# A streaming encoder layer on eight cores: norms of past tokens from squares of transposed tiles, summed by products beside the gates

## The chip, the cores and the metric

The kernel runs on the eight cores of one Trainium2 chip. Each core owns 128 of the 1024 tokens and computes what it needs of the tokens before them on its own; the cores don't exchange data. The time is the device time of the slowest core, in microseconds. A core has a matrix engine (TensorE, PE in the profile; its weight loads are PEld), a vector engine (VectorE, DVE), an engine for functions of one input (ScalarE, ACT), GpSimd (POOL) and SyncE (SP), which issues most of the DMA transfers. They run side by side and wait for each other by semaphores.

## What is computed

One layer: an RMS norm, a combined projection, two mixers (windowed attention, and an mLSTM matrix memory with input and forget gates), an output projection, and a gated convolutional feed-forward. What matters here is the norm in front of the projection, and the tensors that are made of it for the past:

```python
h = rmsnorm(x, norm1_g[l])          # x * rsqrt(mean(x*x) + EPS) * g
z = h @ w_in + b_in                 # all projections in one
aq, ak, av, mq, mk, mv, mo, mi, mf = jnp.split(z, idx, axis=-1)
mqk = jax.nn.silu(causal_dwconv(jnp.concatenate([mq, mk], axis=-1), w_qk_conv, b_qk_conv))
# mlstm_chunkwise: state C = sum over past tokens of weight(mi, mf) * k * v, then q @ C
```

A core computes the mLSTM state over all past tokens from their norms, keys and gates (`mk`, `mi`, `mf`), and everything else for its own 128 tokens and a short halo.

## The kernel before

The past (896 tokens, masked where a core has fewer) comes in two layouts. `xp` is transposed: eight tiles, each 128 features x 896 tokens, used as moving operand. `xt` is by rows: seven tiles, each 128 tokens x 1024 features, used late as stationary operand of the memory products. The own tokens come as two halves `xo`, transposed, four feature tiles of 256 tokens each.

**The opening.** For each feature tile k the key products (line 1187) multiply the tile with two blocks of key weights `wk`, MK and MK+1. The precision is split: ScalarE makes the high parts (`high`, lines 496 and 503) and VectorE the low ones (`low`, lines 771 and 774), and TensorE adds three products, high-high, high-low and low-high. One tile takes 12 instructions, into banks 0 to 3. The gate products (line 1195) multiply the raw tile with `past_w`, 32 columns wide, four token ranges into the four 32-row groups of bank 4; they stand after k = 3 (tiles 0 to 3) and after k = 7 (tiles 4 to 7). `SPLITS` is the order in which high and low parts are made.

**Own norms.** ScalarE squares the two own halves (line 516), VectorE adds them up (lines 797 to 799), TensorE sums over features with a matrix of ones after k = 4 (line 1200), ScalarE takes the root (line 558), VectorE the reciprocal (line 803) and scales the own tiles (line 808), four for each half, after the low parts of xp6 and of xp7.

**Past norms.** ScalarE squares each row tile with an accumulated sum (`x_square`, line 528), takes the root of the seven sums (line 532), VectorE the reciprocal `rstd` (line 820). TensorE turns `rstd` (line 1217) so that it can scale the past keys (line 842).

**Behind the opening.** TensorE does the projections of MK and MK+1 for the own tokens (`z_block`, line 1147), transposes the copied gates (lines 1207 and 1208), does the own gates (line 1211), turns the norms, and goes on with the blocks MQ, AK, AV, AQ and so on. From there the order of instructions on each engine is written out by hand, with waits between the engines.

**Transfers.** SP issues all big transfers in the order of `LOADS`. A transfer goes to one of 15 slots of 512 KB; a slot that has been used is loaded again once its old content was read, so SP waits in this order too (lines 385 to 392). Before: the eight xp tiles with the key weights and the own halves, then the seven row tiles, then the blocks of weights from MQ on. The identity, four rows of masks and a key mask go between xp3 and the first own half (lines 405 to 407).

Of the kernel before, what the change touches and what calls it, by code (L numbers as in the profile page):

```python
# [12 lines left out]
P = 128  # L13
D = 1024
# [27 lines left out]
Z = E + 4  # L42
# [17 lines left out]
for _name, _cols in (("g1", NK), ("b_in", ZT), ("g2", NK), ("g_att", 4), ("g_ml", ML_HEADS),  # L60
# [15 lines left out]
         ("xp", 4), ("xo", 1), ("xp", 5), ("xp", 6), ("xp", 7)]  # L76
LOADS += [("xt", i) for i in range(PT)]
LOADS += [("w", b) for b in range(MQ, UP)]

# [33 lines left out]
def hymba_kernel(nc, x_prior_t, x_own_t, x_rows, w_blocks, w_key, w_down, w_gate, vectors, rows4, ident_in, key_mask, v_bias,  # L113
                 final_g, x_res, out):
    with ExitStack() as ctx:
# [50 lines left out]

        xg = at(K_AT + 2 * (PR + 4) * 4, "xg", [NK, E])
        rstd_past = kc[:, 1, :]
        kp = at(K_AT, "kp", [PT, 2 * P])
        mt = at(K_AT + 2 * (PR + 4) * 4, "mt", [NK, 2 * P])  # L170
        junk = at(ROWS_AT, "junk", [D])
        rows_at = [ROWS_AT + ROW_BYTES]
# [42 lines left out]
        b_v = sb("b_v", [P, ML_HEADS, ML_V])  # L215
        ones = sb("ones", [P, P])
        head_sel = sb("head_sel", [P, ML_HEADS, ML_HEADS])
        eps, unused = sb("eps", [P, 1]), sb("unused", [1, 1])
        one = sb("one", [P, 1])
        zeros4 = sb("zeros4", [ML_HEADS, E])  # L220
        ssq, root, rstd = sb("ssq", [P, PT]), sb("root", [P, PT]), sb("rstd", [P, PT])
        small = sb("small", [ML_HEADS, 4])
# [49 lines left out]
        def half_of(h):  # L272
# [5 lines left out]
            act_hi_made act_lo_made down_hi_made down_lo_made gate_w_loaded gain_loaded res_loaded mem_made  # L278
            log_room_made y_stored own_squared own_added own_summed own_rooted x_squared x_rooted x_rstd rstd_turned rstd_kept xo_made gates_done block_done z_made k_kept k_scaled k_folded k_conv k_made
            zc_masked qk_tap0  # L280
# [18 lines left out]
        def raw_of(item):  # L299
            return raw[RAW_SLOT[LOAD_AT[item]]]  # L300
# [5 lines left out]
        def past_part(kind, k):  # L306

            return slice(0, HALF) if kind == "head" else slice(0 if k > 1 else HALF, PR)

        def key_piece(k):  # L310
# [61 lines left out]
        @block.sync  # L372
        def _(sp):

            for n, (kind, k) in enumerate(LOADS):
                slot = RAW_SLOT[n]
                if kind == "w" and k < MQ:
                    continue
                if kind == "xp":

                    loaded = key_loaded[k] if k in key_loaded else raw_loaded[RAW_SLOT[LOAD_AT["w", k // 4]]]
                    sp.dma_start(key_piece(k), w_key[k]).then_inc(loaded, 16)  # L382
                if RAW_LAST[n] is not None:

                    old, m = LOADS[RAW_LAST[n]]
                    if old == "xp":
                        sp.wait_ge(s["lo_made"], SPLITS.index((old, m)) + 1)
                        sp.wait_ge(s["gates_read"], m + 1)
                    else:
                        done = {"xt": "xt_made", "xo": "xo_made", "w": "block_done", "down": "down_lo_made"}[old]  # L390
                        sp.wait_ge(s[done], max(m + 1, MQ) if old == "w" else m + 1)
                elif slot >= RAW:

                    sp.wait_ge(s["m_done"], NK)
                dst = raw[slot]
                if kind == "xp":
                    if k < 2:
                        c = past_part("head", k)
                        sp.dma_start(dst[:, c], x_prior_t[k][:, c]).then_inc(head_loaded[k], 16)
                    c = past_part(kind, k)  # L400
                    sp.dma_start(dst[:, c], x_prior_t[k][:, c]).then_inc(raw_loaded[slot], 16)  # L401
                    if k == 1:
                        sp.dma_start(gate_w[:, :, :], w_gate).then_inc(s["gate_w_loaded"], 16)
                    if k == 3:
                        sp.dma_start(ident[:, :], ident_in).then_inc(s["const_loaded"], 16)
                        sp.dma_start(rows[:, :], rows4).then_inc(s["const_loaded"], 16)
                        sp.dma_start(keys_off[:, :], key_mask).then_inc(s["const_loaded"], 16)
                else:
                    src = {"w": w_blocks, "xo": x_own_t, "xt": x_rows, "down": w_down}[kind]
                    sp.dma_start(dst[:, :], src[k]).then_inc(raw_loaded[slot], 16)  # L410
            sp.wait_ge(s["y_made"], 1)
            sp.dma_start(out[:, HALF:], y[:, HALF:]).then_inc(s["y_stored"], 16)
            sp.wait_ge(s["y_stored"], 32)

        @block.gpsimd
        def _(pool):
# [18 lines left out]
            for h in range(ML_HEADS):  # L435
                nc.gpsimd.memset(head_sel[:, h, h:h + 1], 1.0).then_inc(s["mem_made"], 1)

            pool.wait_ge(s["vec_loaded"], 16)
# [35 lines left out]
        def _(act):  # L474
# [31 lines left out]
            def xt_high(i):  # L506

                act.wait_ge(s["gates_read"], NK)
                act.wait_ge(s["x_rstd"], 1)
                nc.scalar.activation(xt_hi[:, i, :], raw_of(("xt", i))[:, :], ACT.Copy, scale=rstd[:, i:i + 1])\  # L510
                    .then_inc(s["xt_hi_made"], 1)
# [6 lines left out]

            squares = [0]

            def x_square(i):

                wait_raw(act, ("xt", i))
                src = raw_of(("xt", i))[:, :]
                if squares[0]:
                    act.wait_ge(s["x_squared"], squares[0])
                squares[0] += 1
                nc.scalar.activation(junk[:, :], src, ACT.Square, accum_out=ssq[:, i:i + 1]).then_inc(s["x_squared"], 1)

            def x_root():  # L530
                act.wait_ge(s["x_squared"], squares[0])
                nc.scalar.activation(root[:, :], ssq[:, :], ACT.Sqrt, bias=eps[:, :], scale=1.0 / D)\
                    .then_inc(s["x_rooted"], 1)

# [9 lines left out]
            high("xp", 1)  # L544

            high("wk", 2)
            high("xp", 2)
            high("wk", 3)
            high("xp", 3)
            act.wait_ge(s["mem_made"], 12)  # L550
            own_square(0)
            high("wk", 4)
            high("xp", 4)
            own_square(1)
            high("wk", 5)
            high("xp", 5)
            act.wait_ge(s["own_summed"], 1)
            nc.scalar.activation(own_root, bank[7][:, 0:W], ACT.Sqrt, bias=eps[:, :], scale=1.0 / D).then_inc(s["own_rooted"], 1)
            for item in SPLITS[14:]:
                high(*item)  # L560
            act.wait_ge(s["vec_loaded"], 16)
# [12 lines left out]

            for i in range(PT):
                x_square(i)
            x_root()

# [179 lines left out]
        def _(dve):  # L758
# [40 lines left out]
            nc.vector.tensor_tensor(xo[:, 0, :], xo[:, 0, :], xo[:, 1, :], ALU.add).then_inc(s["own_added"], 1)  # L799
            for item in SPLITS[12:14]:  # L800
                low(*item)
            dve.wait_ge(s["own_rooted"], 1)
            after(nc.vector.reciprocal(own_root, own_root))
            for k in range(2):
                low("wk", 6 + k)
                low("xp", 6 + k)
                for n in range(4 * k, 4 * k + 4):
# [4 lines left out]

            dve.wait_ge(s["gates_read"], NK)
            nc.vector.tensor_copy(past_gates[:, 0:P], bank[4][:, 0:P])
            nc.vector.tensor_copy(past_gates[0:96, P:], bank[4][0:96, P:W]).then_inc(s["past_on_dve"], 1)
# [318 lines left out]
        def _(pe):  # L1134
# [34 lines left out]
            for k in range(NK):  # L1169
# [20 lines left out]
                if k == 3:  # L1190
                    pe.wait_ge(s["past_w_made"], 1)
                for g in range(k - 3, k + 1) if k in (3, NK - 1) else ():
                    for q in range(4):
                        n = min(W, PR - q * W)
                        ins = mm(bank[4][32 * q:32 * q + 32, 0:n], past_w[:, g, :], raw_of(("xp", g))[:, q * W:q * W + n],
                                 start=g == 0, stop=g == NK - 1)
                    ins.then_inc(s["gates_read"], 1)
                if k == 4:
                    pe.wait_ge(s["own_added"], 1)
                    mm(bank[7][:, 0:W], ones[:, :], xo[:, 0, :], start=True, stop=True).then_inc(s["own_summed"], 1)  # L1200

            pe.wait_ge(s["xo_made"], 2)
            z_block(MK)
            z_block(MK + 1)
            pe.wait_ge(s["past_on_dve"], DVE_DID["past_copied"])
            pe.wait_ge(s["const_loaded"], 48)
            nc.tensor.transpose(past_turn[0], past_gates[:, 0:P], ident[:, :])
            nc.tensor.transpose(past_turn[1], past_gates[0:96, P:], ident[0:96, 0:96]).then_inc(s["past_on_pe"], 1)

# [396 lines left out]
```

## Time and profile before

| | us |
|---|---|
| three runs | 254.66, 255.45, 290.11 |
| their median | 255.45 |
| the profiled execution, whole | 254.71 |
| its span, slowest core | 252.9 |
| spans of the eight cores | 251.4 to 252.9 |
| TensorE busy | 240.6 |
| VectorE busy | 157.5 |
| ScalarE busy | 135.4 |

The span reaches from the first to the last instruction of a core. Busy time is that in which at least one instruction of an engine ran; since matmuls are pipelined and their ends are modelled, a busy TensorE can still hold short pauses. The granted clock of TensorE was between 0.994 and 0.999 of full speed on all cores. A row of a timeline gives start and duration in microseconds, engine, line, operation and tiles, and how many instructions are merged in it.

### The profile page before, as it was taken

The numbers are of one execution on the slowest core, as the hardware profiler recorded it, in microseconds if no ns is written. First come the engines' busy times: TensorE is split into PE (matmuls) and PEld (weight loads), VectorE is DVE, ScalarE is ACT, GpSimd is POOL, SyncE is SP. The second block draws the span as 40 slices with busy tenths as digits, with TensorE's granted clock in tenths as the row PEclk, the third lists the DMA queues.
The fourth block names the chain that finished last, engine by engine and source line by source line (L and its number), as shares of the span: only waits on it lengthen the run. The fifth ranks groups of instructions, "written<-read, shape, count | busy, mean of one in ns | idle before, by whom it ended". The sixth has DMA issues, their size and how long they took to land.

```text
span 252.9 us, 4828 instructions; the slowest of 8 cores (251.4 to 252.9 us)
## 1 busy us (share of the span) xinstructions
PE 240.6 (95%) x1891; PEld 220.5 (87%) x1891; DVE 157.5 (62%) x363; ACT 135.4 (54%) x292; POOL 7.9 (3%) x35
## 2 busy tenths in 40 slices
PE   6896999999999899999999999999999999999991
PEld 6674769999998799899899999999999999999980
DVE  0546874969679994613443877776756666565652
ACT  4545976776798546213144554645444534544454
POOL 2030010000000020001000000000000000000000
PEclk9999999999999999999999999999999999999997
DMA  6999999989117741006999999999999999980002
GB/s 117 295 310 312 335 291 315 319 273 262 66 38 216 239 169 49 0 0 186 248 315 343 316 297 333 343 323 351 325 321 296 317 338 345 334 314 21 3 0 83
DMA packets 18254, 59.18 MB, mean 234 GB/s; under 512 B 2292, under 2 KB 3956, under 8 KB 18232
## 3 DMA queue, kind: packets, MB, share of 16 engines
q1 hardware_dynamic: 17432, 57.15, 70.9%
q0 software_dynamic: 368, 1.32, 1.9%
q10 hardware_dynamic: 432, 0.40, 0.5%
q8 instruction: 15, 0.25, 0.5%
q14 instruction: 7, 0.06, 0.1%
HBM read 58.34 MB, written 0.52 MB: 233 GB/s over the span
## 4 chain that ended last, share of the span: by engine, by line
PE 74%; DVE 8%; ACT 5%; DMA 5%; SPq 4%; issue 2%; DVEq 0%; ACTq 0%
PE ps L1482 31%; PE ps L1147 8%; PE ps L1491 7%; PE ps L1434 6%; DMA raw<-in_x_prior_t 5%; PE ps L1494 4%; PE ps L1139 2%; PE ps L1187 2%; PE ps L1140 2%; PE ps L1141 2%; PE ps L1421 1%; DVE kc L859 1%; DVE qk L869 1%; SPq L382 1%; SPq L401 1%
## 5 line engine op out<-in xcount | busy, mean ns | idle before, releaser
L1482 PEld LDWEIGHTS ps<-h,raw 128*128 128x128 f32 x480 | 55.9, 190 | 1.3
L1482 PE MATMUL ps<-h,raw 128*128 128x130 f32 x480 | 56.1, 274 | 0.0
L1147 PE MATMUL ps<-xo,raw 128*128 128x130 f32 (+2 forms) x288 | 37.5, 289 | 0.0
L1147 PEld LDWEIGHTS ps<-xo,raw 128*128 128x128 f32 x288 | 35.5, 191 | 1.3 <-issue 0.4
L1103 DVE TENSOR_TENSOR down_lo<-raw,down_hi 128x1024 fp32r<-128x1024 f32 x15 | 18.4, 1226 | 9.8 <-ACT down_hi L725 9.8
L1109 DVE SCALAR_TENSOR_TENSOR u_lift<-ps,vec,u_lift 128x128 f32<-128x128 f32 x42 | 14.7, 350 | 10.4 <-ACT u_lift L733 9.7
L733 ACT ACTIVATE u_lift<-ps,vec 128x128 f32<-128x128 f32 x21 | 9.6, 456 | 20.5 <-PE ps L1482 20.5
L1139 PE MATMUL ps<-kp_hi,xt_hi 128*128 128x256 f32 x56 | 16.6, 296 | 1.2 <-DVE kp_lo L989 0.6
L739 ACT ACTIVATE act_hi<-act_f 128x128 fp32r<-128x128 f32 x22 | 6.8, 310 | 20.2 <-DVE act_f L1117 20.2
L1482 PE MATMUL ps<-h,raw_rows 128*128 128x130 f32 x144 | 17.1, 275 | 0.0
L1482 PEld LDWEIGHTS ps<-h,raw_rows 128*128 128x128 f32 x144 | 16.7, 190 | 0.2
L1140 PE MATMUL ps<-kp_lo,xt_hi 128*128 128x256 f32 x56 | 15.8, 283 | 0.0
L1141 PE MATMUL ps<-kp_hi,xt_lo 128*128 128x256 f32 x56 | 15.8, 283 | 0.0
L725 ACT ACTIVATE down_hi<-raw 128x1024 fp32r<-128x1024 f32 x15 | 15.6, 1042 | 0.0
L1109 DVE SCALAR_TENSOR_TENSOR u_gate<-ps,vec,u_gate 128x128 f32<-128x128 f32 x42 | 14.6, 348 | 0.7
L1491 PE MATMUL ps<-down_hi,act_hi 128*128 128x512 f32 x42 | 14.8, 433 | 0.0
L774 DVE SCALAR_TENSOR_TENSOR xp_lo<-raw,vec,xp_hi 128x896 fp32r<-128x896 f32 (+2 forms) x10 | 9.6, 963 | 7.8 <-ACT xp_hi L503 7.8
L1494 PE MATMUL ps<-down_hi,act_lo 128*128 128x512 f32 x42 | 13.2, 395 | 0.0
L1491 PE MATMUL ps<-down_lo,act_hi 128*128 128x512 f32 x42 | 13.1, 394 | 0.0
L503 ACT ACTIVATE xp_hi<-raw,vec 128x896 fp32r<-128x896 f32 (+2 forms) x10 | 8.8, 892 | 7.8 <-DMA raw<-in_x_prior_t 7.7
L1139 PEld LDWEIGHTS ps<-kp_hi,xt_hi 128*128 128x128 f32 x56 | 10.7, 191 | 2.2 <-DVE kp_lo L989 2.0
L686 ACT ACTIVATE mt<-ps,vec 128x256 f32<-128x256 f32 x8 | 3.8, 475 | 16.5 <-PE ps L1141 16.5
(287 smaller groups left out, 434.0 us busy)
## 6 DMA issues: line engine op xcount, KB each, us to landing
raw<-in_w_blocks SPq DMA_DIRECT2D x54, 512.0 KB, 17.9
raw<-in_w_down SPq DMA_DIRECT2D x15, 512.0 KB, 19.5
raw_rows<-in_w_blocks SPq DMA_DIRECT2D x10, 512.0 KB, 19.3
raw<-in_x_rows SPq DMA_DIRECT2D x7, 512.0 KB, 15.8
raw_rows<-in_w_down SPq DMA_DIRECT2D x7, 512.0 KB, 19.3
raw<-in_x_prior_t SPq DMA_DIRECT2D x6, 448.0 KB, 11.9
raw_x<-in_w_blocks SPq DMA_DIRECT2D x4, 512.0 KB, 19.1
raw<-in_w_key SPq DMA_DIRECT2D x8, 128.0 KB, 8.3
```

Source lines behind the costliest of these rows:

```text
L725: nc.scalar.activation(down_hi[i % 3][:, :], raw_of(("down", i))[:, :], ACT.Copy).then_inc(s["down_hi_made"], 1)
L733: nc.scalar.activation(dst[i % 2][:, :], up_of(i, j)[:, 0:P], ACT.Identity, bias=column("b_ffn", c), scale=column("w_ffn", c * FFN_TAPS))\
L1103: nc.vector.tensor_tensor(down_lo[i % 3][:, :], raw_of(("down", i))[:, :], down_hi[i % 3][:, :].bitcast(F32), ALU.subtract).then_inc(s["do ...
L1109: ins = nc.vector.scalar_tensor_tensor(out=dst[i % 2][:, :], in0=up_of(i, n)[:, j:j + P], scalar=column("w_ffn", c * FFN_TAPS + j), in1=ds ...
L1139: mm(dst, a_hi, b_hi, start=first, stop=False, **how)
L1140: mm(dst, a_hi, b_lo, start=False, stop=False, **how)
L1141: return mm(dst, a_lo, b_hi, start=False, stop=last, **how)
L1147: ins = mm(dst, w_part(b, k), xo[:, k, first:], start=k == 0, stop=k == NK - 1)
L1434: ins = mm(bank[n % OUT_BANKS][:, 0:E], w_part(WOUT + n, k), mix, start=k == 0, stop=k == NK - 1)
L1482: ins = mm(up_bank(i, j)[:, 0:E], w_part(b, k), moving[:, k, :], start=k == 0, stop=k == NK - 1)
L1491: mm(bank[6 + n], a[:, :], w[:, n * HALF:(n + 1) * HALF], start=False, stop=False, skip_group_check=True)
L1494: ins = mm(bank[6 + n], a_lo[:, :], w_hi[:, n * HALF:(n + 1) * HALF], start=False, stop=i == FT - 1, skip_group_check=True)
```

## The change

- The sums of squares of the past tokens no longer come from row tiles. ScalarE squares each transposed tile (128 x 896) into one of three buffers, right behind its high part; TensorE sums a tile's squares over features by four products with `square_w`, a matrix of 32 columns with ones in column 8 and zeros elsewhere, into the same bank and rows as the gates. They so become an extra row of the gates and are transposed with them. ScalarE takes the root straight from the transposed result (two instructions).
- The squares' products stand behind the gates at k = 3 (tiles 0 to 2), behind the key products of k = 5 (tiles 3 and 4) and behind the gates at k = 7 (tiles 5 to 7). The sum of the own squares moves from k = 4 to k = 5.
- The projections of MK and MK+1 are done by halves of the features; the transposes stand between the halves.
- VectorE makes the low parts of xp6 ahead of the own reciprocal, and those of xp7 ahead of all own tiles. ScalarE takes the own root after xp6's high part.
- The row tiles are loaded in turns with the blocks of weights from MQ on. The own halves keep their place. Identity, rows and key mask are issued after xp7.

```diff
+for _i in range(PT):
+    LOADS += [("w", MQ + _i), ("xt", _i - 1)] if _i else [("w", MQ)]
+LOADS += [("w", MQ + PT), ("xt", PT - 1)]
+LOADS += [("w", b) for b in range(MQ + PT + 1, UP)]
-LOADS += [("xt", i) for i in range(PT)]
-LOADS += [("w", b) for b in range(MQ, UP)]
...
+        def square_of(k):
+            return (squares_of[:, 0, :], squares_of[:, 1, :], third_square[:, :])[k % 3]
...
                     if old == "xp":
                         sp.wait_ge(s["lo_made"], SPLITS.index((old, m)) + 1)
+                        sp.wait_ge(s["x_squared"], m + 1)
                         sp.wait_ge(s["gates_read"], m + 1)
...
-                    if k == 3:
+                    if k == NK - 1:
                         sp.dma_start(ident[:, :], ident_in).then_inc(s["const_loaded"], 16)
...
+            def x_square(k):
+                if k > 2:
+                    act.wait_ge(s["x_added"], k - 2)
+                nc.scalar.activation(square_of(k), raw_of(("xp", k))[:, 0:PR], ACT.Square).then_inc(s["x_squared"], 1)
...
-            for i in range(PT):
-                x_square(i)
-            x_root()
+            act.wait_ge(s["past_on_pe"], PE_DID["past_turned"])
+            for n in range(2):
+                ins = nc.scalar.activation(root[:, n::2], past_turn[n].rearrange("p (q r) -> p q r", r=32)[:, :, 8],
+                                           ACT.Sqrt, bias=eps[:, :], scale=1.0 / D)
+            ins.then_inc(s["x_rooted"], 1)
...
-            for item in SPLITS[12:14]:
+            for item in SPLITS[12:16]:
                 low(*item)
             dve.wait_ge(s["own_rooted"], 1)
             after(nc.vector.reciprocal(own_root, own_root))
+            for item in SPLITS[16:]:
+                low(*item)
             for k in range(2):
-                low("wk", 6 + k)
-                low("xp", 6 + k)
...
             dve.wait_ge(s["gates_read"], NK)
+            dve.wait_ge(s["x_added"], NK)
             nc.vector.tensor_copy(past_gates[:, 0:P], bank[4][:, 0:P])
...
-                for g in range(k - 3, k + 1) if k in (3, NK - 1) else ():
+                for g, squares in {3: [(g, False) for g in range(4)] + [(g, True) for g in range(3)],
+                                   5: [(3, True), (4, True)],
+                                   7: [(g, False) for g in range(4, 8)] + [(g, True) for g in range(5, 8)]}.get(k, ()):
+                    if squares:
+                        pe.wait_ge(s["mem_made"], 10 + ML_HEADS)
+                        pe.wait_ge(s["x_squared"], g + 1)
...
-                if k == 4:
+                if k == 5:
                     pe.wait_ge(s["own_added"], 1)
```

On TensorE, in the key stage, the sum of the own squares (`ps<-xo,ones`) stood between the products of xp4 and those of xp5, before:

```order
L1187 MATMUL ps<-xp_lo,wk_hi 128x512
L1187 MATMUL ps<-xp_lo,wk_hi 128x384
L1200 MATMUL ps<-xo,ones 128x256
L1187 MATMUL ps<-xp_hi,wk_hi 128x512
L1187 MATMUL ps<-xp_hi,wk_hi 128x384
```

Now it stands behind xp5, with the products of squares 3 and 4 ahead of it:

```order
L1203 MATMUL ps<-xp_lo,wk_hi 128x384
L1217 MATMUL ps<-squares_of,square_w 32x256 x3
L1217 MATMUL ps<-squares_of,square_w 32x128
L1217 MATMUL ps<-squares_of,square_w 32x256 x3
L1217 MATMUL ps<-squares_of,square_w 32x128
L1223 MATMUL ps<-xo,ones 128x256
L1203 MATMUL ps<-xp_hi,wk_hi 128x512
```

The own sum moved back by one tile's key products and two tiles' squares.

On ScalarE, around the own root (`xo<-ps,eps`), the rows from xp4's high part on were, before:

```order
L503 ACTIVATE xp_hi<-raw,vec 128x896
L516 ACTIVATE xo<-raw 128x1024
L496 ACTIVATE wk_hi<-raw 128x256
L503 ACTIVATE xp_hi<-raw,vec 128x896
L558 ACT_TABLE_LOAD
L558 ACTIVATE xo<-ps,eps 128x256
L496 ACTIVATE wk_hi<-raw 128x256
L503 ACTIVATE xp_hi<-raw,vec 128x896
L496 ACTIVATE wk_hi<-raw 128x256
L503 ACTIVATE xp_hi<-raw,vec 128x896
L528 ACTIVATE junk,ssq<-raw 128x1024 x7
```

The same stretch now, from xp5's high part on:

```order
L516 ACTIVATE xp_hi<-raw,vec 128x896
L537 ACTIVATE squares_of<-raw 128x896
L509 ACTIVATE wk_hi<-raw 128x256
L516 ACTIVATE xp_hi<-raw,vec 128x896
L568 ACT_TABLE_LOAD
L568 ACTIVATE xo<-ps,eps 128x256
L537 ACTIVATE third_square<-raw 128x896
L509 ACTIVATE wk_hi<-raw 128x256
L516 ACTIVATE xp_hi<-raw,vec 128x896
L537 ACTIVATE squares_of<-raw 128x896 x2
```

The own root moved behind xp6, a square stands between it and xp7's parts, and the squares of row tiles are gone.

## Rows read from the trace of the kernel before

**Rows 1.** The page's head and its part 1: busy us, share, instructions.

```profile
span 252.9 us, 4828 instructions; the slowest of 8 cores (251.4 to 252.9 us)
PE 240.6 (95%) x1891; PEld 220.5 (87%) x1891; DVE 157.5 (62%) x363; ACT 135.4 (54%) x292; POOL 7.9 (3%) x35
```

**Rows 2.** Busy time by stage: stretch, length, engines' busy us, PEclk, DMA share, GB/s.

```profile
18.00:25.00 7.00, 4.83 (x45) 3.34 (x44) 4.26 (x6) 3.98 (x6) 0.00 (x0) 1.00 1.00 309
...
138.00:243.00 105.00, 105.00 (x818) 99.96 (x817) 70.07 (x162) 52.47 (x109) 0.00 (x0) 1.00 0.85 279
```

**Rows 3.** All waits of TensorE's matmuls: us in total, times, longest.

```profile
PE ps L1187 <- ACT xp_hi L503: 3.3, 5, 1.1
PE ps L1167 <- POOL ones L426: 1.1, 1, 1.1
PE ps L1200 <- DVE xo L799: 1.0, 1, 1.0
PE ps L1139 <- DVE kp_lo L989: 0.6, 2, 0.4
PE ps L1139 <- DVE kp L982: 0.5, 1, 0.5
PE ps L1258 <- DVE diagonal L900: 0.2, 1, 0.2
```

**Rows 4.** Timeline of TensorE in the opening; in brackets the idle time before.

```profile
17.89 1.93 PE L1195 MATMUL ps<-raw,past_w 128*32 128x256 f32 x32
20.94 1.08 PE L1187 MATMUL ps<-xp_hi,wk_hi 128*128 128x512 f32 x4 [1.12 <-ACT xp_hi L503]
...
24.69 0.70 PE L1200 MATMUL ps<-xo,ones 128*128 128x256 f32 x2 [1.04 <-DVE xo L799]
25.25 1.08 PE L1187 MATMUL ps<-xp_hi,wk_hi 128*128 128x512 f32 x4
...
28.27 1.08 PE L1187 MATMUL ps<-xp_hi,wk_hi 128*128 128x512 f32 x4 [0.32 <-ACT xp_hi L503]
```

**Rows 5.** The chain that ended last, in order of time: start, us, what.

```profile
24.15 1.04 ACT xp_hi L503
...
25.21 1.28 ACT L558
...
26.51 0.48 ACT xo L558
26.98 0.30 ACT wk_hi L496
27.29 0.94 ACT xp_hi L503
...
34.41 1.86 PE ps L1195 x20
36.26 3.85 PE ps L1147 x32
```

**Rows 6.** Waits of TensorE's weight loads: us in total, times, longest.

```profile
PEld ps L1187 <- DVE xp_lo L774: 0.7, 2, 0.4
PEld ps L1187 <- DVE wk_lo L771: 0.7, 2, 0.4
PEld ps L1195 <- issue: 0.6, 2, 0.3
```

**Rows 7.** Timeline of ScalarE, two rows.

```profile
17.36 1.06 ACT L516 ACTIVATE xo<-raw 128x1024 f32<-128x1024 f32 x1 [2.16 <-DMA raw<-in_x_own_t]
...
41.37 0.64 ACT L572 ACTIVATE zc<-ps,vec 128x134 f32<-128x134 f32 x2 [1.70 <-PE ps L1211]
```

**Rows 8.** Timeline of VectorE, one row.

```profile
27.02 1.75 DVE L803 RECIPROCAL xo<-xo 128x256 f32<-128x256 f32 x1 [0.64 <-ACT xo L558]
```

**Rows 9.** Timeline of SP's issues, two rows.

```profile
6.18 0.74 SPq L405 DMA_DIRECT2D ident<-in_ident_in  x1
...
7.94 0.44 SPq L410 DMA_DIRECT2D raw<-in_x_own_t  x1
```

## What I predict

> **What bounds the kernel now.** I read the page's head first. The profiled execution took 254.71 us, its slowest core's span is 252.9, and TensorE is busy for 240.6 of that [rows 1]; 1.8 us lie around the span. The 254.71 stand 0.3% under the median of the three runs shown, 255.45, and beside the lowest, 254.66; I add to 254.71. Then the list of TensorE's waits [rows 3], which is complete. It is short: 3.3 us for xp_hi, 1.1 for ones, 1.0 for the own sum, 1.1 in two groups for the weighted keys, 0.2 for a diagonal. No row names a transfer, so a weight that lands earlier shortens nothing. The busy time by stage says the same: from 138 to 243 us TensorE has 105.00 us of 105.00 [rows 2]. What is open to this change is the opening, up to the first projections at 36.26 [rows 5]: there TensorE waits for the past tiles, and the DMA engines' share is 1.00 at 309 GB/s [rows 2]. After that, TensorE's work in program order sets the end, and what shifts the first projections shifts the end.
>
> Those waits are not all of it. xp4's and xp5's products take 24.69 - 1.04 - 20.94 = 2.71 and 28.27 - 0.32 - 25.25 = 2.70 us [rows 4], but xp6 and xp7 together take 34.41 - 28.27 = 6.14 [rows 4, 5], 0.74 more than two times 2.70. The waits of the weight loads show where: 0.7 us for xp_lo and 0.7 for wk_lo, in two waits each [rows 6], because VectorE first does the reciprocal of 1.75 us at 27.02 [rows 8] and the scaling of own tiles. The Trainium skill (Trainium Kernel Development and Optimization, Reading a trace) warns that matmul busy time misjudges a kernel, since matmuls are pipelined. By that rule the added products could vanish into pauses that no wait of TensorE shows; the trace agrees for these 0.74 us, which I count below.
>
> **The change, part by part.**
>
> *TensorE's new work.* Eight squares, four products each: 32 of the shapes of the gate products. Sixteen of those take 1.86 us [rows 5], 0.116 each, so the squares cost 3.72: 1.40 after the gates of k=3, 0.93 at k=5, 1.40 after the gates of k=7. The splits add none: the projections of MK and MK+1 are the same 32 passes, 3.85 us [rows 5]; only the transposes move between their halves.
>
> *Entering the 32-column shape.* The weight loads stand still 0.3 us at each of two entries, waiting for nothing that is shown [rows 6]. At k=3 and k=7 the squares follow gates of the same shape; k=5 makes one new entry and one exit. The gates' 1.86 holds one entry already, so the squares without it could be (1.86 - 0.3) / 16 = 0.098 each, 3.12 in all; two further changes at 0.3 bound the other side. I take 3.72 and 0.1 for the new pair. The Trainium skill (TensorEngine Tiling (Array Packing), Tiling Modes) says that changing the tiling mode drains the engine; by that rule the pair would cost up to 0.6, and the sum below would come to 256.9. The 0.3 us rows agree with it in kind.
>
> *Transfers.* Identity, rows and key mask (64, 14 and 32 KB by their shapes) now go behind xp7. At 309 GB/s their 113 kB take 0.36 us; the issues take SP from 6.18 to 7.94, 1.76 us [rows 9]. With the engines' share at 1.00 [rows 2] bytes decide, not issues: I take 0.4 for xp4, the own tiles, xp5, xp6 and xp7, with 0 and 1.76 as ends. The query weights, now issued right behind xp7 and the constants rather than behind the row tiles and the first own half, come early: nothing waited for them. Row tiles come later, the last one behind the projections of MK, but the first reader of that tile stands behind the attention's exponentials. SP's new wait on x_squared is met by about 23, and holds only row tiles and later weights.
>
> *ScalarE.* Removed: seven squares of row tiles. Their end was not waited for: ScalarE itself waited 1.70 us for TensorE at 41.37 [rows 7]. Added: eight squares of 896. The nearest row is a 1024 square at 1.06 [rows 7]; by columns that is 0.93, with 0.93 to 1.06 as ends. Squares 0 to 3 lie in waits for tiles; square 4 follows xp5. The own root now waits for a sum that stands at k=5, after squares 3 and 4, not at k=4. Its table load of 1.28 [rows 5] has no wait in front and stays hidden. Behind that root stand square 5, wk7, xp7: 0.48 + 0.93 + 0.30 + 0.94 [root, wk and xp from rows 5] = 2.65 after the sum, against 2.70 of xp6's products. So xp_hi 7 comes just in time; each 0.1 beyond costs 0.1.
>
> *VectorE.* The low parts of xp6 now precede the reciprocal and those of xp7 precede the own tiles: the 0.74 above goes. The own tiles, eight operations behind xp7's low part, come while TensorE is at the gates and the last squares, and their second half is now asked for half a projection stage, 1.9 us, after the first. The norms' chain (copy gates, transpose, root, reciprocal) lies beside the second half of the projections (1.9) and the own gates; were this cover gone, its root and reciprocal, some 0.8 by my estimate from the 0.48 of the own root, would stand on the path.
>
> **The sum, as a clock on TensorE.** Gates of k=3 end at 17.89 + 1.86 = 19.75 [rows 4, 5]. Squares 0 to 2: 21.15. xp4: 23.85 (its high part, ready before 20.94 [rows 4], no longer decides). xp5's high part: 24.15 + 1.04 - 0.4 = 24.8 [rows 5], so TensorE idles about 1.0 and ends xp5 at 27.55. Squares 3, 4 and the change of shape: 28.6. Own sum, 0.56 [rows 4]: 29.15. Before, xp6 began at 28.27 [rows 4]. xp6 to 31.85, xp7 31.9 to 34.6, gates 36.45, squares 37.85. The projections began at 36.26 [rows 5]: 1.6 later, with 0.1 for the split **1.7**. As a balance: 3.72 for squares, 0.2 for shape and split, less the old idle 1.12 + 1.04 + 0.32 [rows 4] and 0.74, plus 1.0 idle left = 1.66. Behind that all waits stand relative to TensorE as they did, so 254.71 + 1.7 = **256.4**.
>
> **Rivals.**
>
> *Not slower.* If the transfers are paced by SP's issues, xp5 comes up to 1.76 earlier; from 1.0 on TensorE idles no more before xp5, and 1.0 of the sum goes: +0.7. With squares at 0.098 another 0.6 goes: +0.1, about 254.9. For it: SP issues back to back; against it: engines at 1.00. Even then it does not come below 254.5, since the products must still be done.
>
> *ScalarE becomes the bound before xp7.* If the table load runs only after the own sum, or the squares queue up behind one another through their three buffers (each from the fourth on waits for TensorE to have read the one three before), xp_hi 7 comes about 1.3 later: 256.4 + 1.3 = 257.7, slower than before by more than runs scatter. It decides as soon as the chain behind the own sum is over 2.70. For it: the slack is 0.05. Against: the load at line 558 ran ahead of its activation, straight behind xp5.
>
> *The work freed on ScalarE shortens the norms.* It would give 254 or less if the projections waited for the old squares of row tiles; against it stand the 1.70 us [rows 7] for which ScalarE, done with them, waited for TensorE.
>
> *Something unseen costs over 5 us*, a late row tile or weight: nothing in the rows speaks for it.
>
> **How the numbers follow.** Forecast (+0.7 to +2.7: 255.4 to 257.4) 0.60; not slower (254.5 to 255.4) 0.18; ScalarE (257.4 to 259) 0.15; freed ScalarE 0.03; unseen 0.04. The range reaches from 254.6 to 258.6: the bounds with about 0.4 of scatter at either end. A measurement here tells about 2% from no change, 5.1 us: the first three cases all lie within it. Faster by over 2%: 0.02; within: 0.93; slower: 0.05.
>
> **What would show it.** Right: 32 more products on TensorE with about 3.7 us; the wait for the own sum gone and one of about 1 us before xp5; xp6 and xp7 at 2.7 each; first projection near 37.9, the up-projections starting 1.7 later, the tail the same length. Wrong: a wait of TensorE for xp_hi before xp7 (ScalarE), no wait before xp5 (issues paced the transfers), or any TensorE wait for a transfer after 40 us.

## The result, and the profile after

| | before | changed |
|---|---|---|
| median, beside each other on one chip | 254.22 us | 256.52 us |
| ratio | | 1.0085, 95% interval 1.0060 to 1.0111 |
| the profiled execution, whole | 254.71 us | 256.19 us |
| its span, slowest core | 252.9 us (core 2) | 254.4 us (core 6) |
| spans of the eight cores, mean | 252.0 us | 253.9 us |

The change costs 0.85%, some 2.2 us (0.0085 x 254.2; 1.5 to 2.8 by the interval). By 2% that is no change. TensorE's granted clock differs between executions and between chips, whichever kernel runs: where the cores of a die are granted 0.81 to 0.91 instead of 0.98 or more, these two kernels need 268 to 292 us, so medians are compared only beside each other on one chip, and spans only on cores at the full clock. The page's head, to be laid beside [rows 1], shows where: TensorE is busy 3.2 us longer, with 64 instructions more. These are the 32 products of the squares; the profile counts each twice, as it counts the 16 gate products of a half as x32 [rows 4]. ScalarE, which was relieved, is busy 1.3 us less.

```profile
span 254.4 us, 4954 instructions; the slowest of 8 cores (253.1 to 254.4 us)
PE 243.8 (96%) x1955; PEld 223.8 (88%) x1955; DVE 157.5 (62%) x363; ACT 134.1 (53%) x287; POOL 8.1 (3%) x37
```

TensorE's waits of core 6, which answer to [rows 3]. The wait for the own sum is gone, every wait behind the opening is what it was, and no row names a transfer:

```profile
PE ps L1203 <- ACT xp_hi L516: 2.7, 5, 1.0
PE ps L1183 <- POOL ones L435: 1.1, 1, 1.1
PE ps L1155 <- DVE kp_lo L1005: 0.6, 2, 0.4
PE ps L1155 <- DVE kp L998: 0.5, 1, 0.5
PE ps L1287 <- DVE diagonal L916: 0.2, 1, 0.2
```

Busy time by stage, against [rows 2], with the second stretch moved by 2 us. The opening is now full, and from the up-projections on TensorE has 105 us of 105 as before:

```profile
18.00:25.00 7.00, 7.00 (x76) 5.07 (x75) 4.32 (x7) 5.69 (x9) 0.46 (x2) 1.00 1.00 320
140.00:245.00 105.00, 105.00 (x817) 99.92 (x816) 70.00 (x162) 52.13 (x109) 0.00 (x0) 1.00 0.84 277
```

The chain that ended last, core 6, in order of time (start, us, what), against [rows 5]:

```profile
19.40 3.15 PE ps L1217 x35
22.55 5.08 PE ps L1203 x24
27.63 0.99 PE ps L1217 x10
28.62 0.64 PE ps L1223 x2
...
29.29 0.47 ACT xo L568
29.77 0.84 ACT third_square L537
30.61 0.30 ACT wk_hi L509
30.91 0.94 ACT xp_hi L516
...
31.90 2.71 PE ps L1203 x12
34.61 3.15 PE ps L1217 x35
37.76 2.02 PE ps L1229 x16
```

Gates and three squares take 3.15 each time, where the gates alone took 1.86 [rows 5]: 1.29 for twelve products. Squares 3 and 4 take 0.99. xp4 and xp5 run in one piece of 5.08 with no pause, and between xp6 and xp7 the chain leaves TensorE for ScalarE: root, square, two high parts. From the first gates to the first projection that is the one place where the bound is no longer TensorE.

**All cores, not only the slowest.** The pages of before and after show different cores, and each core's tiles land at their own time. So the table takes the start of the same rows of TensorE's timeline on all eight cores, and their means (us). "The mean core" stands for such a mean from here on.

| stretch on TensorE | before | changed | difference |
|---|---|---|---|
| first gates to xp4 | 2.10 | 3.15 | +1.05 |
| xp4 to xp5 | 3.88 | 2.55 | -1.33 |
| xp5 to xp6 | 2.69 | 3.87 | +1.18 |
| xp6 to xp7 | 2.65 | 2.99 | +0.34 |
| xp7 to second gates | 3.07 | 2.64 | -0.43 |
| second gates to first projection | 1.85 | 3.16 | +1.31 |
| first projection to MQ | 6.07 | 5.90 | -0.17 |
| MQ to the end | 210.89 | 210.90 | +0.01 |

The first gates start at 18.81 and 18.75. From there to the first projection it is 16.24 before and 18.36 after, +2.12; with -0.17 and -0.06 that is the 1.9 us by which the mean span grows. (The own sum stands between xp4 and xp5 before and between xp5 and xp6 after, so those two rows belong together: -0.15, with 0.99 of squares in it.) The changed opening takes 18.35 to 18.37 us on every core, where before it took 15.48 to 18.30, by how late each core's tiles landed: TensorE now paces it everywhere. On the pages alone, the same stretch is 36.19 - 17.89 = 18.30 before and 37.69 - 19.33 = 18.36 after, as if nothing had happened there. Core 2 was before's slowest because of its pauses in this stretch; core 6 is the slowest after because its gates start last of the eight, 1.4 us later than core 2's did before.

### The profile page after: what moved, and what is told of

Its sections match the earlier page's. It is cut to its first block, busy times and chain, and to the rows that moved or that the text cites. A ratio compares the mean times of both kernels' runs of the same rounds, so it can differ in the third digit from the quotient of the medians.

```text
span 254.4 us, 4954 instructions; the slowest of 8 cores (253.1 to 254.4 us)
## 1 busy us (share of the span) xinstructions
PE 243.8 (96%) x1955; PEld 223.8 (88%) x1955; DVE 157.5 (62%) x363; ACT 134.1 (53%) x287; POOL 8.1 (3%) x37
## 4 chain that ended last, share of the span: by engine, by line
PE 78%; DVE 8%; ACT 5%; DMA 4%; SPq 2%; issue 2%; DVEq 0%; ACTq 0%
PE ps L1511 31%; PE ps L1520 7%; PE ps L1163 7%; PE ps L1463 6%; PE ps L1203 4%; DMA raw<-in_x_prior_t 4%; PE ps L1523 3%; PE ps L1217 3%; PE ps L1155 2%; PE ps L1157 2%; PE ps L1156 2%; PE ps L1229 2%; PE ps L1450 1%; DVE kc L875 1%; DVE qk L885 1%
## 5 line engine op out<-in xcount | busy, mean ns | idle before, releaser
L1163 PE MATMUL ps<-xo,raw 128*128 128x130 f32 (+2 forms) x256 | 33.5, 289 | 0.0
L1163 PEld LDWEIGHTS ps<-xo,raw 128*128 128x128 f32 x256 | 31.8, 191 | 0.9
L748 ACT ACTIVATE u_lift<-ps,vec 128x128 f32<-128x128 f32 x21 | 9.6, 456 | 20.2 <-PE ps L1511 20.2
L754 ACT ACTIVATE act_hi<-act_f 128x128 fp32r<-128x128 f32 x22 | 6.8, 310 | 20.2 <-DVE act_f L1133 20.2
L748 ACT ACTIVATE u_gate<-ps,vec 128x128 f32<-128x128 f32 x21 | 9.5, 453 | 5.2 <-PE ps L1511 5.2
```

The source lines that it names most:

```text
L748: nc.scalar.activation(dst[i % 2][:, :], up_of(i, j)[:, 0:P], ACT.Identity, bias=column("b_ffn", c), scale=column("w_ffn", c * FFN_TAPS))\
L1163: ins = mm(dst, w_part(b, k), xo[:, k, first:], start=k == 0, stop=k == NK - 1)
```

## The experiments

The record numbers the chips: experiments 1 to 4 ran on chip 9, 5 to 10 on chip 12, 11 on chip 0 and 12 on chip 6. The kernel before ran beside them each time. Stretches of the opening can be laid side by side throughout, except in experiment 7: in all others that the text reads, the granted clock is 1.00 on every core from the first gates to MQ.

**1. The products of the squares, without their columns.** For tiles 0 to 6 one product of one column stands in place of the four; everything else of the change stays. This leaves out the norms' sums.

```diff
-                    for q in range(4):
-                        n = min(W, PR - q * W)
+                    for q in range(1 if squares and g < NK - 1 else 4):
+                        n = 1 if squares and g < NK - 1 else min(W, PR - q * W)
```

> Edit: of the squares' products for tiles 0 to 6 only one product of one column is left (tile 7 keeps its four); the past norms are then wrong in value, everything else stays. Theory A (TensorE's added products set the delay): the products took about 0.11 us each, 28 of 32 go, 3.0 us; part comes back as waits for the past tiles, so the first projection starts about 2.0 to 2.6 us earlier on each core than in the changed kernel, the whole is 253.8 to 254.5 us, no different from before by more than 0.3. Theory B (ScalarE's longer queue delays xp7's high part): squares, root and high parts on ScalarE stay, so no more than 1.0 us is won, 255.4 or more. Theory C (the moved transfers cost): nothing is won, 256.3.

Measured: 253.85 us, ratio 0.9997 (0.9977 to 1.0018), as theory A had it. First gates to first projection: 16.23 on the mean core, as before's 16.24. Without these columns nothing of the change's cost is left: the products are what makes the changed kernel slower. The rest of the change is still in place, with ScalarE's squares, the moved transfers, the reordering and the relieved ScalarE, and adds up to nothing that can be measured in the time.

**2. The constants back ahead of xp4. 3. The row tiles back ahead of the weights.** Two moves of transfers undone, one at a time.

```diff
-                    if k == NK - 1:
+                    if k == 3:
                         sp.dma_start(ident[:, :], ident_in)
```

> Edit: identity, rows and key mask are issued after xp3 again, as before the change; all else as changed. Theory A: the own halves and xp4 to xp7 land some 0.5 us later, but in the changed kernel TensorE streams through xp4 to xp6 with xp5's high part 0.8 us ahead of use, so the whole grows by 0 to 0.4, 256.3 to 256.8. Theory C (the constants' place is worth as much as I predicted or more): 0.7 to 1.5 more, with a wait of TensorE before xp5.

```diff
-for _i in range(PT):
-    LOADS += [("w", MQ + _i), ("xt", _i - 1)] if _i else [("w", MQ)]
-...
+LOADS += [("xt", i) for i in range(PT)]
+LOADS += [("w", b) for b in range(MQ, UP)]
```

> Edit: the row tiles are loaded ahead of all weights from MQ on again; all else as changed. Theory A: no wait for a transfer stands in TensorE's way after 40 us in either order, so 256.1 to 256.7, no change. Theory C (weights or row tiles in turns cost or give): at least 0.7 either way.

Measured: 255.86 us, ratio 1.0084 (1.0057 to 1.0111), and 256.05 us, ratio 1.0087 (1.0055 to 1.0120), on the chip of experiment 1. Neither differs from the changed kernel's 1.0085, to some 0.7 us by the intervals, and the opening's stretch is 18.36 and 18.40 on the mean core: with the products in, where these transfers stand is worth nothing that can be measured.

**4. The own sum after xp4 again.** One number, the feature tile behind which the own sum stands.

```diff
-                if k == 5:
+                if k == 4:
```

> Edit: the sum of the own squares goes back behind xp4's products on TensorE; ScalarE's order stays. Theory A with B's part at its measured size: the own sum finds its operand ready (VectorE has it at about 24.6, TensorE comes at 25.0), the own root follows the table load at once, xp7's high part comes 1 us or more earlier, and the 0.2 to 0.4 us of TensorE before xp7 go: 255.9 to 256.2. If ScalarE's queue were the main cost (theory B), 1 us or more would be won: 255.4 or less.

Measured: 255.36 us, ratio 1.0057 (1.0033 to 1.0080), 0.5 to 0.7 us under experiments 2 and 3 on the same chip, though the intervals overlap; first gates to first projection is 17.92 on the mean core, 0.44 less than 18.36. The time lies at theory B's bound of 255.4 and not in A's range, but the stretch shows a gain of 0.4, not of 1 us: ScalarE's queue was a small part of the cost. ScalarE's timeline of its slowest core, 3, shows why: the root follows the table load without a wait, and xp7's high part is done at 29.42, where TensorE asks for it at 30.61.

```profile
25.56 1.28 ACT L568 ACT_TABLE_LOAD   x1
26.86 0.47 ACT L568 ACTIVATE xo<-ps,eps 128x256 f32<-128x256 f32 x1
27.23 0.94 ACT L537 ACTIVATE third_square<-raw 128x896 f32<-128x896 f32 x1
28.07 0.41 ACT L509 ACTIVATE wk_hi<-raw 128x256 fp32r<-128x256 f32 x1
28.38 1.04 ACT L516 ACTIVATE xp_hi<-raw,vec 128x896 fp32r<-128x896 f32 x1
```

So the place of the own sum cost 0.4 us of the 2.1.

**5 to 7, on chip 12: the changed kernel again; the order alone; the squares added up on GpSimd.** The order alone is the kernel before with three things moved and none added: constants behind xp7, the own root behind xp6's high part, the low parts of xp6 ahead of the own reciprocal and those of xp7 ahead of the own tiles. In the last one GpSimd adds the eight squares and TensorE sums once, four products between the halves of the projections; the transposes then stand behind the second half, VectorE copies the keys ahead of the gates, and ScalarE makes xp7's high part ahead of square 5.

```diff
# the order alone, against the kernel before
-                    if k == 3:
+                    if k == NK - 1:
...
-            for item in SPLITS[12:14]:
+            for item in SPLITS[12:16]:
                 low(*item)
             dve.wait_ge(s["own_rooted"], 1)
             after(nc.vector.reciprocal(own_root, own_root))
+            for item in SPLITS[16:]:
+                low(*item)
...
# the squares on GpSimd, against the changed kernel
...
+            for k in range(1, NK):
+                pool.wait_ge(s["x_squared"], k + 1)
+                nc.gpsimd.tensor_tensor(square_of(0), square_of(0), square_of(k), ALU.add)
...
```

> Edit: none, the changed kernel beside the next two on one chip. All theories: 1.006 to 1.011 of the time of before; from the first gate product to the first own projection 18.3 to 18.5 us on every core, where before has 16.2 on the mean of its cores.

> Edit: the kernel before with three moves of the change alone: the constants behind xp7, the own root behind xp6's high part, VectorE's low parts ahead of reciprocal and own tiles. Norms from row tiles, loads, products and the whole projections as before. Theory A: the pauses inside xp6 and xp7 (0.7) and the wait before xp6 go, so the first projection comes 0.5 to 1.0 earlier; but then TensorE reaches the turning of the norms before the row tiles' squares are done and waits there (as it does for 0.8 us on the core with the earliest opening in the trace of before), so the whole is 0 to 0.6 us faster than before, ratio 0.997 to 1.000. Rival (nothing behind the opening waits for row tiles): 0.7 to 1.0 faster, no wait before the turned norms.

> Edit: the changed kernel, but GpSimd adds the eight tiles of squares up (seven additions of 128 x 896), and TensorE sums the result over features with one group of four products between the halves of the first projections, not eight groups; xp7's high part ahead of square 5. Theory A: 28 products, 3.0 us, leave TensorE; without waits for GpSimd the whole falls by about 2.0 to 2.6 against the changed kernel, to 0.997 to 1.001 of before. It needs an addition to take no more than 2 us each; no trace shows one. Rival (GpSimd is too slow or is held up beside VectorE): TensorE waits for the added squares behind the first half, and the whole stays at 1.003 or more.

Measured: medians 275.50, 273.35 and 285.64 us beside 273.89 of the kernel before. The changed kernel stands 0.6% above before, the same sign as in the result, and its opening takes 18.35 to 18.48 us on all eight cores, as expected. On cores 0, 1, 4 and 5, at the full clock, the changed kernel's spans are 252.9 to 253.6 and those of the order alone 250.2 to 252.2. GpSimd made it far worse: cores 4 and 5, at 0.98 of the clock, have 263.8 and 263.4, and first gates to first projection is 26.2 on the mean core. Core 4's timelines of GpSimd and VectorE show how:

```profile
18.13 2.28 POOL L466 TENSOR_TENSOR squares_of<-squares_of,third_square 128x896 f32<-128x896 f32 x1
20.55 2.76 POOL L466 TENSOR_TENSOR squares_of<-squares_of 128x896 f32<-128x896 f32 x1
23.46 2.88 POOL L466 TENSOR_TENSOR squares_of<-squares_of,third_square 128x896 f32<-128x896 f32 x1
26.48 2.33 POOL L466 TENSOR_TENSOR squares_of<-squares_of 128x896 f32<-128x896 f32 x1
```

```profile
21.46 2.94 DVE L817 TENSOR_TENSOR xo<-xo 128x1024 f32<-128x1024 f32 x1
24.43 2.45 DVE L818 TENSOR_TENSOR xo<-xo 128x512 f32<-128x512 f32 x1
26.92 2.18 DVE L819 TENSOR_TENSOR xo<-xo 128x256 f32<-128x256 f32 x1
```

The three additions of VectorE took 1.23, 0.69 and 0.43 us in the kernel before (core 4, VectorE's timeline):

```profile
22.48 1.23 DVE L797 TENSOR_TENSOR xo<-xo 128x1024 f32<-128x1024 f32 x1 [0.17 <-ACT xo L516]
23.75 0.69 DVE L798 TENSOR_TENSOR xo<-xo 128x512 f32<-128x512 f32 x1
24.47 0.43 DVE L799 TENSOR_TENSOR xo<-xo 128x256 f32<-128x256 f32 x1
```

Beside GpSimd each ends only after the GpSimd addition that was running when it began, plus about its own time: the first ends at 24.40, and GpSimd's second addition at 23.31; the second at 26.88, GpSimd's third at 26.34. TensorE then waits 4.85 us once for a low part that VectorE makes too late (core 4, TensorE's timeline):

```profile
29.49 1.86 PE L1208 MATMUL ps<-xp_hi,wk_lo 128*128 128x512 f32 x4 [4.85 <-DVE wk_lo L791]
31.15 1.70 PE L1208 MATMUL ps<-xp_lo,wk_hi 128*128 128x512 f32 x4
```

Behind the wait TensorE is also slower: these two groups of four products take 1.86 and 1.70 us, at xp4 0.97 and 1.08. From 29.4 to 33.1 us the granted clock of this core is 0.50, the lower of its two levels, after TensorE was busy for 0.04 us from 24.6 to 29.4. Taking the products off TensorE by these additions on GpSimd is no way out here, since VectorE is on the path too.

**8 to 11. The order alone, in parts and again.** On chip 12: the order alone, the same without the constants' move, and the constants' move by itself; then the order alone on chip 0, at the full clock in the profiled execution.

> The kernel before with three things moved and none added: constants ordered behind xp7, the own root behind xp6's high parts, the low parts of xp7 ahead of the own reciprocal and scaling. On the four undisturbed cores of the earlier run it was at 250.2 to 252.2 us of span against 251.7 to 252.9. Theory (the kernel before lost its time in the opening to order, not to the norms' sum): 252.5 to 254.0 us, ratio 0.994 to 0.999, the first projection about 1 us earlier than before, part of it lost again at the first weights, which core 4 waited 1.1 us for. Rival (the memory already limits the stretch behind the opening, so nothing earlier there is kept): ratio 0.999 to 1.003.

> As the kernel before, with the own root behind xp6 and xp7's low parts ahead of the own reciprocal, but the constants where they were, ahead of xp4. If the constants' place is worth nothing to the end, this is within 0.002 of the run that moves them too; if the tiles 0.4 us earlier are worth it, it is 0.3 to 0.5 us slower than that run.

> The kernel before with the constants behind xp7 and nothing else. If the tiles' landings hold up the opening on the slowest core, the second gates come 0.3 to 0.5 us earlier and the time is 0.3 to 0.5 us lower, 0.998 to 0.999; if ScalarE and VectorE hold it up, or the weights behind it, no change: 0.999 to 1.001.

> The same kernel as in the run with the order alone, to be read at the full clock: on the slower chips it was at 273.35 beside 273.89 us and at 275.34 beside 275.29, the second with five cores waiting 0.3 to 1.3 us for the reciprocal of the row tiles' norms and one 1.5 us for its first weights. Theory (the order's 1.5 us at the first projection are mostly taken back there): 0.995 to 1.000. Rival (at the full clock they are kept): 0.992 to 0.995.

Measured: ratios 1.0009 (0.9984 to 1.0034), 1.0007 (0.9978 to 1.0035), 1.0005 (0.9974 to 1.0035), and on chip 0 0.9997 (0.9969 to 1.0024). The order alone makes no difference to the time that can be measured. The medians fall to experiment 8's rival and to experiment 11's theory, and in 9 and 10 to no difference by the constants' place. TensorE's stretches on the mean core do differ (us):

| | first gates to first projection | first projection to MQ | both |
|---|---|---|---|
| before | 16.24 | 6.07 | 22.31 |
| the order alone, experiments 6, 8, 11 | 15.32, 15.09, 15.12 | 6.36, 6.37, 6.58 | 21.68, 21.46, 21.70 |
| without the constants' move, 9 | 15.91 | 5.87 | 21.78 |
| the constants' move alone, 10 | 15.66 | 6.00 | 21.66 |
| changed | 18.36 | 5.90 | 24.26 |

The order brings the first projection 0.9 to 1.15 us closer to the first gates, and 0.3 to 0.5 of that is gone by MQ, which starts 21.5 to 21.8 us after the first gates whichever part of the order is moved. Some is kept: over all timed executions on chip 0, the cores at the full clock have a mean span of 250.8 us (78 spans) against 251.3 of the kernel before (110). But the slowest core sets the time, and by its median ratio nothing of this can be told from scatter. Chip 0's core 5 shows where part of the gain goes, in TensorE's, VectorE's and ScalarE's timelines:

```profile
39.07 0.98 PE L1219 MATMUL ps<-ident,rstd 128*128 128x128 f32 x7 [1.47 <-DVE rstd L822]
```

```profile
38.81 0.20 DVE L822 RECIPROCAL rstd<-root 128x7 f32<-128x7 f32 x1 [3.52 <-ACT root L532]
```

```profile
37.30 1.06 ACT L528 ACTIVATE junk<-raw 128x1024 f32<-128x1024 f32 x1 [0.62 <-DMA raw<-in_x_rows]
...
38.48 0.30 ACT L532 ACTIVATE root<-ssq,eps 128x7 f32<-128x7 f32 x1
```

TensorE waits for the norms that it is to turn, VectorE for the root, ScalarE for the last row tile to land. Counted from the first gates, the last of ScalarE's squares of row tiles ends at 20.5 us on the mean core before and at 20.2 here, 0.3 earlier, while the first projection comes 1.1 earlier. In the kernel before this stood just behind TensorE: core 2 passed the place at 41.25 without a wait, but core 1, with an earlier opening, waited:

```profile
39.94 0.98 PE L1217 MATMUL ps<-ident,rstd 128*128 128x128 f32 x7 [0.84 <-DVE rstd L820]
```

**12. The order alone, with norms that need one row tile.** The seven squares are taken from 256 columns of the first row tile, which leaves out the norms of the other six tiles.

```diff
-                wait_raw(act, ("xt", i))
-                src = raw_of(("xt", i))[:, :]
+                wait_raw(act, ("xt", 0))
+                src = raw_of(("xt", 0))[:, 0:W]
...
```

> The kernel with the order alone, whose row norms are now seven squares of 256 columns of the first row tile, so that they wait for no later row tile (this leaves out the norms of the other six tiles). Theory (the landing of the last row tile holds the turning of the norms and took the order's gain back): TensorE's wait for the reciprocal of the norms is gone on every core, the stretch from the own first projection to the MQ block is 5.9 us instead of 5.7 to 7.4, and the mean span falls by about 0.7 to near 250.2 us at the full clock; ratio 0.992 to 0.997. Rival (the weights behind the row tiles hold it next, since the memory works through the same bytes): the wait moves to the weights of MQ, and the span stays at 250.9, ratio 0.997 to 1.001.

Measured: 273.28 us beside 273.29 of the kernel before. In the profiled execution cores 2 to 7 had 0.986 of the clock or more. The wait for the norms is gone, and where nothing else comes up the stretch is short: core 2 starts MQ 5.87 us after its first projection and ends at 249.7. But five of these six cores wait 0.5 to 2.3 us for weights, as core 4 does, whose span is 253.9:

```profile
PE ps L1149 <- DMA raw<-in_w_blocks: 2.3, 1, 2.3
```

So the rival of this run holds: behind the row tiles stand the weights. On the mean core MQ starts 21.5 us after the first gates, no earlier than with the wait for the norms. Over all timed executions, the cores at the full clock have a mean span of 251.0 us (46 spans) against 251.2 of the kernel before (42), not the 0.7 less of the theory. An earlier opening runs into transfers that are hardly earlier: between 20 and 40 us the DMA engines have no room, as busy time by stage shows for core 1 of experiment 8 (the last two columns are the DMA share and GB/s).

```profile
20.00:40.00 20.00, 18.80 (x146) 15.57 (x141) 15.06 (x27) 16.06 (x28) 0.92 (x5) 1.00 1.00 316
```

The change does take the row tiles off this path, but what it adds to TensorE keeps the opening so long that no core gets there early: against the order alone in experiment 11, its opening is 18.36 - 15.12 = 3.24 us longer.

## Why the prediction was right or wrong

The forecast of +1.7 us came out at +2.2 (1.5 to 2.8). The mechanism, more work on a TensorE that paces the opening, was right; that the size came so close is in part luck, as two large terms were wrong and nearly cancel. The steps:

- **Only the opening moves: held.** From MQ to the end it is 210.89 and 210.90 us on the mean core.
- **Squares 3.72: a little too much.** 1.29 + 0.99 + 1.29 = 3.57, 0.112 a product.
- **The new shape 0.1, the split 0.1: small, as forecast.** Twelve products behind gates take 1.29, 0.1075 each; eight with their own entry and exit take 0.99, 0.13 above eight at that price. The forecast's 0.116 a product held an entry already, so squares and shape are 3.57 together and not 3.82. From the first projection to MQ the changed kernel needs 5.90, where core 2 of before, which waited for nothing there, needed 42.07 - 36.19 = 5.88. The weight loads' stops are three now, 0.3 each, against two in [rows 6]:

```profile
PEld ps L1217 <- issue: 0.9, 3, 0.3
```

  The Trainium skill's rule (TensorEngine Tiling (Array Packing), Tiling Modes) that a change of the tiling mode drains the engine agrees with these stops. They are of the weight loads; the 0.6 that I had worked out from it for the pair did not come on TensorE's path.
- **TensorE idles 1.0 before xp5: this step failed.** xp4 and xp5 run in one piece on all eight cores. I had taken ScalarE's start on xp5 from [rows 5], 24.15, and moved it by 0.4, and the gates' start from [rows 4], 17.89. Both are core 2's, where xp5 is the latest of the eight cores and the gates are the earliest: 6.26 us apart, and 4.10 on the mean core. Core 1's ScalarE began xp5's high part 2.2 us earlier in the same execution. In the changed kernel, core 6 begins it at 23.21 and has it 0.8 us before TensorE needs it at 25.03. ScalarE's timelines, core 1 before and core 6 after:

```profile
21.91 1.05 ACT L503 ACTIVATE xp_hi<-raw,vec 128x896 fp32r<-128x896 f32 x1 [0.70 <-DMA raw<-in_x_prior_t]
```

```profile
23.21 1.03 ACT L516 ACTIVATE xp_hi<-raw,vec 128x896 fp32r<-128x896 f32 x1
```

  The prediction named a missing wait here as the sign that SP's issues pace the transfers, with up to 1.76 to gain. The runs speak against it: moving the constants brings xp5's products 0.4 to 0.5 earlier, not 1.76 (last step).

- **The old pauses, 1.12 + 1.04 + 0.32 + 0.74 = 3.22: the same fault.** They were core 2's, the longest. I took 3.22 away and left 1.0, a net 2.2. On the mean core the change took away 3.57 - 2.12 = 1.45. That 1.45 already has the new 0.45 before xp7 (next step) taken off, so the mean core's old pauses were some 1.9: I removed 1.3 too much and left 1.0 too much, from one root. With the 0.45 the net saving was 0.8 too large, the added work 0.35 too large, which is the 0.4 between 1.7 and 2.1. (As written, the forecast's balance adds up to 1.70, not 1.66, and the low end of its first rival to 254.8, not 254.9.)
- **xp_hi 7 just in time, 2.65 against 2.70: missed by 0.4.** ScalarE's chain was right: 0.47 + 0.84 + 0.30 + 0.94 = 2.55. The other side was not. xp6's products start before the own sum has ended, and they need 2.55 to the next tile, not 2.70. TensorE's timeline, core 6:

```profile
28.55 0.70 PE L1223 MATMUL ps<-xo,ones 128*128 128x256 f32 x2
28.90 1.16 PE L1203 MATMUL ps<-xp_hi,wk_hi 128*128 128x512 f32 x4
...
31.90 1.08 PE L1203 MATMUL ps<-xp_hi,wk_hi 128*128 128x512 f32 x4 [0.21 <-ACT xp_hi L516]
```

  From xp6 to xp7 it is 3.00, so 0.45 above 2.55. The ScalarE rival was thus the case in a small size: at 0.4, not the 1.3 that a late table load would have cost. Experiment 4 takes it away, 0.44.
- **The low parts' waits of 0.74 vanish: held.** No row of the weight loads names xp_lo or wk_lo any more. Part of the gain goes to the late high part: second gates minus xp6 is 5.72 before and 5.63 after.
- **The relieved ScalarE gains nothing: held on core 2, not on all.** Cores 1 and 5 of before waited 0.84 and 0.35 for the norms. That is the -0.17 in the table, and with a shorter opening it becomes a wait of up to 1.5 (experiment 11). The rival that I gave 0.03 named ScalarE's squares; the run shows the landing of the row tiles behind them.
- **Constants 0.4 earlier: right, without value here.** From experiment 9 to 8 the constants' move brings xp5's products on the mean core from 24.42 to 23.93, and counted from the first gates from 5.97 to 5.55; from before to experiment 10 it is 5.98 to 5.51. Undone in the changed kernel, it costs nothing that can be measured (1.0084).

## What to carry to other kernels

Read the terms of an opening on all cores, not on the page's: here the landing of one tile differed by 2.2 us between cores of one execution, and the page, which shows the slowest core, had the longest pauses of the eight, more than the change could remove on the others. Work moved onto the engine that bounds the kernel costs its full count, 32 products at 0.112 us here, less the pauses that the rest of the change removes: against the kernel before 2.12 of 3.57 were left, against the order alone 3.24. Before shortening a stretch, look for what stands just behind it without a wait: here the last row tile and then the weights, which took back a quarter to a half of what the order alone had gained, and left nothing measurable in the time.

## What the runs showed that I had not expected

GpSimd's additions of 128 x 896 take 2.1 to 2.9 us, and VectorE's additions that begin beside one last 2.18 to 2.94 us instead of 0.43 to 1.23 (experiment 7); the expectation had a GpSimd that is held up beside VectorE, not a VectorE that waits. The Trainium skill (SBUF — State Buffer, SBUF: two separate sides) says that the port pair which the two engines share is locked for a whole instruction, also against a VectorE operation with two inputs in that memory; by that rule VectorE's addition should last until GpSimd's ends and then take its own time, and the rows of experiment 7 agree: 23.31 + 1.23 = 24.54 against an end at 24.40.
